# A decoder trunk on one core: the first two tiles, in place of one, run k-tile by k-tile beside the statistics

## The edit

In each of the five places the first two tiles go k-step by k-step between the statistics or the projection: a k-step of tile 0 and then one of tile 1, each into its own pair of banks, and the loops behind begin at tile 2. The arithmetic is the same.

```diff
         def first_tile(pe, t0, base, waits, x=part_of(xh), lo=part_of(xl)):
 
             def beside(kt):
-                if kt == 0:
-                    pe.wait_ge(s_bank, t0 + 1)
-                    pe.wait_ge(s_wl, base + 1)
                 for w in waits(kt):
                     pe.wait_ge(*w)
-                mm = pe_step(pe, 0, 0, x, lo, kt, True, True)
-                if kt == KD - 1:
-                    mm.then_inc(s_tile, 1)
+                for m in range(2):
+                    if kt == 0:
+                        pe.wait_ge(s_bank, t0 + m + 1)
+                        pe.wait_ge(s_wl, base + m + 1)
+                    mm = pe_step(pe, m, m, x, lo, kt, True, True)
+                    if kt == KD - 1:
+                        mm.then_inc(s_tile, 1)
             return beside
@@ pe_split, and the same in pe_ffn (up_tile)
             if begun:
-                for m in range(1, 4):
+                for m in range(2, 4):
                     tile(m)
```

## What the kernel has to compute

```python
for li in range(DEPTH):
    xn = rmsnorm(h, g[0])
    mix = mix_even(xn, ...) if li % 2 == 0 else mix_odd(xn, ...)   # begins with xn @ w_in
    h = h + rmsnorm(mix, g[1])
    f = jnp.square(jax.nn.relu(rmsnorm(h, g[2]) @ W['ffn_up'][li])) @ W['ffn_down'][li]
    h = h + rmsnorm(f, g[3])
    h = h + jax.nn.sigmoid(h @ W['ple_gate'][li]) * (p[li] @ W['ple_proj'][li])
```

## Baseline

| | |
|---|---|
| median of 3 runs | 2133.39 us (2132.77 to 2137.81) |
| profiled execution: own time, span | 2133.83 us, 2132.0 us |
| TensorE matmul, weight load busy | 1961.5 us (92%), 1801.6 us (85%) |
| VectorE, ScalarE busy | 1000.6 us (47%), 673.6 us (32%) |
| chain that ended last, by engine | PE 85%, DVE 10%, ACT 3% |

### Profiler output for the unedited kernel

One profiled execution on the slowest core, in us unless ns is written; L12 is line 12 of the kernel. 1 busy time (PEld: TensorE's weight loads), 2 busy tenths in 40 slices (PEclk: granted clock), 3 DMA queues, 4 the chain that ended last, 5 costly groups with the idle time before them and its releaser, 6 DMA issues.

```text
span 2132.0 us, 39826 instructions
## 1 busy us (share of the span) xinstructions
PE 1961.5 (92%) x16915; PEld 1801.6 (85%) x16915; DVE 1000.6 (47%) x1493; ACT 673.6 (32%) x928; POOL 68.4 (3%) x78
## 2 busy tenths in 40 slices
PE   7987888788588999999999999999999899999999
PEld 6967776677366999999999976666899799999988
DVE  5537672655613532342266745556642643234244
ACT  4222313333213432332243123335432433233222
POOL 0000000111000000000000000000001000000000
PEclk9989996889779999999999999999999999999999
DMA  5312111000211233223313224444322133233231
GB/s 188 97 32 79 40 32 42 2 3 3 99 74 60 80 92 95 89 89 91 116 50 119 89 85 182 176 179 180 108 90 89 54 95 89 89 92 96 89 99 61
DMA packets 44758, 187.14 MB, mean 88 GB/s; under 512 B 5480, under 2 KB 5992, under 8 KB 39272
## 3 DMA queue, kind: packets, MB, share of 16 engines
q1 hardware_dynamic: 44648, 185.53, 26.7%
HBM read 160.48 MB, written 25.03 MB: 87 GB/s over the span
## 4 chain that ended last, share of the span: by engine, by line
PE 85%; DVE 10%; ACT 3%; issue 2%; DMA 0%; POOL 0%; DVEq 0%; SPq 0%; ACTq 0%; POOLq 0%
PE ps L2141 52%; PE ps L2027 7%; PE ps L332 3%; PE ps L735 3%; PE ps L1689 2%; PE ps L2298 2%; PE ps L2092 1%; DVE h_a L1917 1%; PE ps L2102 1%; PE ps L2086 1%; PE ps L1713 1%; PE ps L350 1%; PE ps L1675 1%; PE ps L2082 1%; PE ps L2039 1%
## 5 line engine op out<-in xcount | busy, mean ns | idle before, releaser
L2132 DVE TENSOR_TENSOR w_low<-slot,w_high 128x1024 fp32r<-128x1024 f32 x240 | 293.6, 1224 | 490.5 <-ACT w_high L2128 490.3
L2128 ACT ACTIVATE w_high<-slot 128x1024 fp32r<-128x1024 f32 x240 | 254.1, 1060 | 774.1 <-PE ps L2141 686.2
L2141 PE MATMUL ps<-x_high,w_high 128*128 128x260 f32 x1600 | 327.2, 286 | 6.3 <-issue 4.8
L2141 PE MATMUL ps<-x_high,w_low 128*128 128x260 f32 x1600 | 322.7, 283 | 0.0
L2141 PE MATMUL ps<-x_low,w_high 128*128 128x260 f32 x1600 | 322.3, 283 | 0.0
L2141 PE MATMUL ps<-hidden_high,w_high 128*128 128x260 f32 x1536 | 310.8, 283 | 0.1
L2141 PE MATMUL ps<-hidden_high,w_low 128*128 128x260 f32 x1536 | 309.5, 283 | 0.0
L2141 PE MATMUL ps<-hidden_low,w_high 128*128 128x260 f32 x1536 | 308.9, 283 | 0.0
L2141 PEld LDWEIGHTS ps<-x_high,w_high 128*128 128x128 f32 x1600 | 248.9, 189 | 9.1 <-issue 7.6
L2141 PEld LDWEIGHTS ps<-x_high,w_low 128*128 128x128 f32 x1600 | 247.1, 189 | 0.0
L2141 PEld LDWEIGHTS ps<-x_low,w_high 128*128 128x128 f32 x1600 | 246.5, 189 | 0.0
(11 more groups left out here) (555 smaller groups left out, 2617.4 us busy)
## 6 DMA issues: line engine op xcount, KB each, us to landing
slot<-in_w SPq DMA_DIRECT2D x240, 512.0 KB, 3.8
h_a<-in_rst SPq DMA_DIRECT2D x16, 1024.0 KB, 4.9
out_rst_o<-h_a SPq DMA_DIRECT2D x16, 1024.0 KB, 3.9
slot<-in_w SPq DMA_DIRECT2D x2, 2048.0 KB, 8.4
h_a<-in_x SPq DMA_DIRECT2D x4, 520.0 KB, 5.2
h_a<-in_x SPq DMA_DIRECT2D x1, 2080.0 KB, 8.1
out_y<-h_a SPq DMA_DIRECT2D x8, 260.0 KB
con<-in_con SPq DMA_DIRECT2D x1, 2062.0 KB, 15.7
```

The costliest lines, as they stand in the source:

```text
L2128: nc.scalar.activation(wh[c % 2], raw[c % 4], ACT.Copy).then_inc(s_wh, 1)
L2132: nc.vector.tensor_tensor(wl[c % 2], raw[c % 4], wh[c % 2].bitcast(F32), ALU.subtract).then_inc(s_wl, 1)
L2141: mm = pe.matmul(ps[:, 2 * par + hf, 0:HALF], w[c % 2][:, at], y(kt, hf), start=(start and kt == 0 and w is wh and y is x), stop=(stop and ...
```

## Timing with the edit

The kernel now needs 0.88% more time.

The change takes 2153.11 us (2150.77 to 2155.65) against 2133.33 us; the ratio is 1.0088, 95% interval 1.0071 to 1.0106. The kernel is slower by about 19.8 us; 10.2 us were forecast, and the time lies outside the range.

A forecast was written before the change was run, and what follows sets the result against it. The prediction took serial chains behind the statistics and in the gates as the limit, with VectorE pacing the next tiles. Input product 5.0, gates 4.6 and FFNs 0.6 made 10.2 us over 2133.4: 2143.5 us, range 2138.0 to 2149.0.

The forecast's parts named there:

- 5.0 forecast: Input product: six second-tile steps ahead of the last statistics (4.3 us) and a weights wait (1.1), partly overlapping, cost 5.0 us.
- 2.3 each forecast: Two gates: the first tile ends one step before the second, leaving weights, table load and sigmoid open, about 2.3 us each.
- 0.3 each forecast: Two FFNs: statistics about 1.2 us later against at most 0.9 us gain, so a loss of 0.3 us each.
- The way to the other side: Whole kernel: later mixer waits absorb the 5.0, the sigmoid's chain hides, FFNs keep 0.9 each: 2131.6 us; chance faster 0.04.
- The sigmoid's chain: Gates: weights, table load and sigmoid, 2.98 us less a step of 0.72; hidden in the faster case.

## Review

### Why the forecast had the right sign and half the size

The main cause of the 19.8 us is that the second tile's early steps bring forward work that nothing was waiting for, and so push the third tile behind serial chains that the second tile had covered before; each such wait of TensorE then cost a stretch at half clock besides. How late a place is, is read from one VectorE instruction behind it in the profiles of both kernels. The five places (the input product of layer 0, two FFNs, two gates) lose 21.5 us in this way, of which the mixers (the recurrent part of each layer, which the change does not touch) give 2.0 back: 13.65 us are third tiles that start late, and 7.9 us the half-clock stretches behind that start. Nearly half, 9.4 us, arises in the input product (7.8 and 8.8 us in two other profiles with the same input product).

- **The input product: right cause, size missed (5.0 forecast, 9.4 measured).** The forecast said that six steps of the second tile delay the last statistics (the sums of squares for the norm), and with them root, reciprocal, eviction and the third tile's weights. So it was: with the eight statistics steps put ahead of both tiles, the reciprocal started at 20.3 in place of 36.8 us, the product gained 1.1 us, and the kernel took 2143.6 in place of 2153.1 us. The 5.0 took 0.72 us for every added step, the step at full clock. In the trace the first steps ran at half clock until about 26 us (20.4 before, where a pair of matmuls goes from 0.64 to 0.40 us, and 22.3 in another profile with one tile), so the root, and with it the third tile, came 7.7 us later; that is the step that failed here, and why the clock rose later is not shown. Behind the third tile's wait of 5.6 us the clock was at half again to near 50 us, another 1.65 us that the forecast put at nothing. With the input product alone changed, the kernel took 2145.3 us.
- **The gates: chain right, clock left out (2.3 each forecast, 2.5 and 3.8 measured).** The forecast said that both tiles end within a step of each other, so that weights, table load and sigmoid stand open; the wait measured 2.35 us in each, as forecast. The step that failed is that it added nothing for what follows a wait: a stretch with a granted clock of 0.57 from 1108 to 1112 us, where the kernel before ran at full clock, and 1.6 us of loss behind the third tile's start in each gate. The first gate lost less because the lag fell by 1.2 us in the projection ahead of its tiles, which ran at half clock for 3.4 us in place of 6.8. With the second tile's last five steps put behind the first tile's end, wait and slow stretch were gone, both gates came out over a microsecond ahead of the kernel before, and the kernel took 2143.9 us.
- **The FFNs: chain right, lateness and clock missed (0.3 each forecast, 2.4 and 3.4 measured).** The forecast had the third tile wait for the reciprocal's chain, and the statistics 1.2 us late, since gaps of 0.7 us per k-tile would take a step. They were 1.5 and 2.4 us late, and the third tiles started 0.97 and 1.83 us late. In the trace before, the statistics' matmuls come every 2.20 us where TensorE has a gap and every 1.60 us where it has none, so a gap leaves 0.6 us for a step of 0.72; and the first two intervals in the second FFN have no gap at all. The clock behind a wait of 3.6 us took about 1.5 us more each.
- **The sum.** With matmuls that nobody reads in the five waits in front of the third tiles the clock stayed full, the five places lost 14.3 in place of 21.5 us, and the kernel took 2147.9 us; the third tiles started as late as with the change. So the forecast of 10.2 missed 7.9 us of clock behind the waits (1.5 to 1.65 us at each of five) and about 3.4 us of lateness: 2.7 more in the input product and 2.2 more in the FFNs than forecast, 1.5 less in the gates.
- **The way to the other side did not come about.** It had the mixer absorb the input product's loss; the lag behind the mixer was 8.88 against 9.37 us ahead of it. The sigmoid's chain did not hide, and neither FFN kept a gain. In single profiles the two mixers moved the lag by -2.6 to +2.8 us from kernel to kernel, with a clock that goes up and down there; what decides this was not tried, so the 2.0 us that they gave back here are not explained.

The Trainium skill tells in "TensorE: Matmul & The Clock Gate", section "HAM oscillation — how this bites in real kernels", of a kernel whose waits send TensorE's clock back to half, so that matmuls behind the wait run slow. The traces agree in this: granted clock 0.50 to 0.57 behind all five waits of 2.35 to 5.61 us, and 1.00 there with the waits filled. They differ in that the section's rule speaks only of gaps longer than the gates' 2.35 us, behind which the clock fell too; the measurement decides. So each new wait is to be priced twice, once as a wait and once as a stretch of slow matmuls; the rows here put the second price at 1.5 to 1.65 us a place.

### What to carry to other kernels

Work pulled forward into gaps pays only if what follows can start earlier too: find what the tile after it waits for, and whether the pulled-forward tile was the cover for that chain. Tiles that share two weight buffers and two pairs of banks should not end together. When a change opens a new wait of TensorE, look at the granted clock behind it and add that loss to the wait (1.5 to 1.65 us a place here); and where the gap is full already (statistics that end a serial chain), put the chain's head first: here that turned 9.4 us of loss into 1.1 us of gain, in part because the statistics then ran in the 4.8 us that TensorE waited for its first weights.

### What the runs showed of the hardware

A wait of 2.35 us between matmuls was enough for a stretch at half clock, and the stretch began when TensorE was already at work again: the wait ended at 1107.04, and the granted clock was 1.00 from 1104 to 1108 us and 0.57 from 1108 to 1112. With seventeen matmuls that nobody reads in that wait it stayed at 1.00 (from 1102 to 1106 us there, the third tile's start). The slow stretch cost 1.6 us beside the wait.
